# A streaming encoder step on eight cores: another order for the front part, with context loaded and normed by token halves

## The chip, the cores and the metric

The program runs on the eight cores of one Trainium2 chip. Every core runs the same program on its own 136 tokens, and no core waits for another. The metric is the device time of the slowest core, in microseconds (us).

## What is computed

One layer of an encoder: a norm, one wide projection into three branches (sparse attention with a top-k, a gated recurrence, attention to 256 memory tokens), a merge, an MLP. The change touches the norms at the front and the first products of them:

```
def rms_norm(x, gain):
    xf = x.astype(jnp.float32)
    y = xf * lax.rsqrt(jnp.mean(xf * xf, axis=-1, keepdims=True) + EPS)
    return (y * gain.astype(jnp.float32)).astype(x.dtype)
...
def memory_kv(mem, gain, w_mem_kv):
    bsz, n = mem.shape[:2]
    mk, mv = jnp.split(rms_norm(mem, gain) @ w_mem_kv, 2, axis=-1)
...
    h = rms_norm(x, lp['pre_mix_gain'])
    a_q, a_k, a_v, i_q, i_k, i_w, b_q, b_f, b_i, b_g, c_q, gates = split_projection(h, lp['w_in'], pos)
```

## The kernel before

Activations lie with the 1024 features as 8 groups of 128 partitions (KT = 8) and the tokens along the free dimension. A core holds three sets of tokens: x_own (its 136), mem (256 memory tokens) and the context c_raw (960 tokens: everything that its keys must cover, HALF = 480 per half). All is float32.

Weights come in slabs of 1 MiB (128 x 2048), one after another, into a ring of N_RAW = 4 buffers. SyncE (SP) issues every load of the front in one fixed order, and ahead of a slab waits until TensorE has finished the unit that used the slab four places earlier (load_slab, L515 to L519).

TensorE (PE) works through a list of units made by make_plan. Each unit writes one PSUM bank, and ScalarE (ACT) or VectorE (DVE) takes it out. The order of the units is the order on every engine: each engine's program walks through the same list and does its share at each unit. Units of the front are:

- own_ss, mem_ss, ctx_ss0, ctx_ss1 (L656): the sums of squares over the features, as products with a matrix of ones. ACT squares, ACT takes the root, DVE inverts it and scales the tokens (norm, context_norm).
- own units (L621): 256 weight columns against x_own, one slab each: iq0, iq1, q0, q1, q2, cq0, cq1, k0, and ik0 with half a slab.
- mk0, mk1 (L740) and mv0, mv1 (L747): memory keys and values, one slab each.
- context units (L611): 128 weight columns against one half of the context, in three passes of 8 products, because weights and context are split into a rounded part (w_hi, c_hi) and a remainder (w_lo, c_lo). The passes are c_hi by w_hi, c_lo by w_hi, c_hi by w_lo. ACT rounds, DVE and GpSimd (POOL) subtract. ik_c00 and ik_c01 are the indexer keys for half 0 and half 1; k_c00 to k_c11 the attention keys.

Before, the list begins own_ss, iq0, iq1, q0, q1, mem_ss, q2, mk0, mk1, mv0, ctx_ss0, ctx_ss1, mv1, cq0, cq1, ik0, k0, ik_c00, ik_c01, iw_p, v08, iw_s, k_c00, k_c01, k_c10, k_c11, and then the indexer's scores (first at L707). ctx_ss0 and ctx_ss1 stand side by side because all squares of the context are summed for the full 960 tokens (L1570). After own_ss's wait, keep_clock issues products of ones that nothing reads, 7 ahead of own_ss and 8 ahead of iq0.

Each logical float32 product shows up as two records in the profile, except those of the three-pass units.

c_sq lies in the memory of c_hi, and c_lo in that of c_raw; m_sq and mem lie in that of w_hi.

Of the kernel before, what the change touches and what calls it, by code (L numbers as in the profile page):

```python
# [29 lines left out]
KT = D_MODEL // P  # L30
# [49 lines left out]
def make_plan():  # L80
# [46 lines left out]
    context("ik", 0, s_ik, 1)  # L127
# [3 lines left out]
    context("k", 0, s_k, 2)  # L131
# [113 lines left out]
ROPES = [Rope(f"iq{j}", "iq", f"iq{j}", j, 0, "k0", "ik_c00") for j in range(2)]  # L245
# [169 lines left out]
def build(nc, io):  # L415
    with ExitStack() as ctx:
# [10 lines left out]
        S.hi_ctx, S.lo_ctx, S.lo_ctx_pool = sem("ctx_rounded"), sem("ctx_low_dve"), sem("ctx_low_pool")  # L427
# [25 lines left out]
        S.mem_summed = sem("mem_summed")  # L453
        S.x1_summed = sem("x1_summed")
# [54 lines left out]
def sync_program(sp, nc, io, b, S, taken, roped, bank):  # L509
# [31 lines left out]
    for s in range(8, N_SLAB):
        load_slab(s)
        if s == 8:
            load(b["rt_own"][:], io["rt_own_idx"], "rt_own_idx")
# [33 lines left out]
def tensor_program(pe, nc, io, b, S, taken, roped, bank):  # L578
# [53 lines left out]
    for n, u in enumerate(UNITS):  # L632
# [4 lines left out]
        if kind == "ss":  # L637
            sq = {"own": b["x_sq"], "ctx": b["c_sq"], "mem": b["m_sq"]}.get(u.which, b["sq"])
            if u.which == "own":
                pe.wait_ge(S.ones_set, 1)  # L640
                keep_clock(out, 7)
            if u.which == "ctx":
                pe.wait_ge(S.summed, KT - 1)
            elif u.which == "mem":
                pe.wait_ge(S.mem_summed, 3)
# [4 lines left out]
            ks = {"own": range(KT), "out": (0, 1, 6, 7), "y": (0, 1, 6, 7)}.get(u.which, (0,))  # L650
# [17 lines left out]
        elif kind == "ctx":  # L668
# [251 lines left out]
def scalar_program(act, nc, io, b, S, taken, roped, bank):  # L920
# [19 lines left out]
    def square_context(i):  # L940
        act.wait_ge(S.got[f"c_raw{i}"], 16)
        k = slice(2 * i, 2 * i + 2)
        A.activation(b["c_sq"][:, k, :], b["c_raw"][:, k, :], ACT.Square).then_inc(S.sq["ctx"], 1)

    def round_context(half):
        c = slice(half * HALF, (half + 1) * HALF)
        for i in range(4):
# [314 lines left out]
def pool_program(pool, nc, io, b, S, taken, roped, bank):  # L1262
# [71 lines left out]
def vector_program(dve, nc, io, b, S, taken, roped, bank):  # L1334
# [221 lines left out]
    for n, u in enumerate(UNITS):  # L1556
        src, kind = bank(n), u.kind

        if u.name == "q0":
            dve.wait_ge(S.sq["mem"], 1)  # L1560
            for i, k in enumerate((4, 2, 1)):
                V.tensor_tensor(b["m_sq"][:, 0:k, :], b["m_sq"][:, 0:k, :], b["m_sq"][:, k:2 * k, :], ALU.add).then_inc(S.mem_summed, 1)
# [317 lines left out]
```

## Time and profile before

| | us |
|---|---|
| three timed executions | 625.05, 646.43, 647.93 (median 646.43) |
| the profiled execution, its own time | 621.84 |
| its span on core 0, the slowest | 620.0 |
| spans of the eight cores | 617.7 to 620.0 |

| engine | busy us of 620.0 |
|---|---|
| PE | 605.0 |
| DVE | 315.4 |
| ACT | 166.6 |
| POOL | 83.5 |

A core's DMA engines moved 100.5 MB, most of it in 81 slabs of 1024 KB. The profile is of one execution; the engines' busy times are shares of its span on core 0. A busy TensorE is one that has products in flight, not one at its peak. In the timeline a row is a run of like instructions: start, length, engine, line, names, and in brackets the idle time ahead of it with what ended it.

### The profile page before, as it was taken

The page shows a single profiled execution, that of the slowest core. Times are in us where ns is not written, and L with a number is a line of the kernel's source. Part 1 is how long each engine was busy: PE and PEld are TensorE (multiplying, and loading weights), DVE is VectorE, ACT ScalarE, POOL GpSimd, SP SyncE. Part 2 cuts the span into 40 slices and gives each one's busy share as a digit, 9 for nine tenths or more (in the row PEclk, how much of TensorE's full clock was granted, in tenths as well). Part 3 has the DMA queues.
Part 4 walks back from the last instruction along what each step waited for, and adds up shares of the span by engine and source line. Part 5 has one row for each costly group of instructions (what it writes and reads, how often), then busy time and mean ns, then how long its engine had stood idle before and what let it go on. Part 6 is the DMA issues. An engine that isn't in the chain of part 4 may idle for free.

```text
span 620.0 us, 10531 instructions; the slowest of 8 cores (617.7 to 620.0 us)
## 1 busy us (share of the span) xinstructions
PE 605.0 (98%) x4516; PEld 566.5 (91%) x4516; DVE 315.4 (51%) x549; ACT 166.6 (27%) x302; POOL 83.5 (13%) x65
## 2 busy tenths in 40 slices
PE   7899999999999999999999999999999999999995
PEld 7887988699899889989989998999999999999995
DVE  3246984499899999952241517543132452210002
ACT  2243532562103203300243356455201311100000
POOL 1000422040306200530004003100000010000001
PEclk9999999999999999999999999999999999999998
DMA  8999702200040401001057434413488769987861
GB/s 244 323 328 327 243 10 74 108 8 20 9 168 1 162 3 69 31 39 66 4 178 261 149 135 154 187 70 135 172 278 289 251 239 301 324 279 274 288 247 37
DMA packets 18478, 100.50 MB, mean 162 GB/s; under 512 B 3296, under 2 KB 5440, under 8 KB 7936
## 3 DMA queue, kind: packets, MB, share of 16 engines
q1 hardware_dynamic: 15200, 94.56, 44.3%
q10 hardware_dynamic: 3232, 5.27, 2.6%
q8 instruction: 36, 0.59, 0.4%
q14 instruction: 10, 0.08, 0.0%
HBM read 96.40 MB, written 2.83 MB: 160 GB/s over the span
## 4 chain that ended last, share of the span: by engine, by line
PE 85%; DMA 8%; DVE 6%; ACT 0%; SPq 0%; issue 0%; DVEq 0%
PE ps L611 29%; PE ps L621 25%; PE ps L913 10%; DMA w_raw<-in_w 8%; PE ps L888 4%; DVE c_raw L1375 2%; PE ps L686 2%; PE ps L762 2%; PE ps L855 2%; PE ps L818 2%; PE ps L725 2%; PE ps L710 2%; PE ps L747 1%; DVE c_lo L1383 1%; DVE rs_ctx L1369 1%; PE ps L841 1%
## 5 line engine op out<-in xcount | busy, mean ns | idle before, releaser
L621 PEld LDWEIGHTS ps<-x_own,w_raw 128*128 128x128 f32 x944 | 111.0, 190 | 7.0 <-DMA w_raw<-in_w 3.8
L621 PE MATMUL ps<-x_own,w_raw 128*128 128x136 f32 x944 | 112.9, 280 | 3.0 <-DMA w_raw<-in_w 3.0
L621 PE MATMUL ps<-h,w_raw 128*128 128x136 f32 x512 | 60.0, 279 | 0.2 <-DVE h L1430 0.2
L621 PEld LDWEIGHTS ps<-h,w_raw 128*128 128x128 f32 x512 | 59.5, 190 | 0.5 <-DVE h L1430 0.4
L913 PE MATMUL ps<-u,w_raw 128*128 128x136 f32 x512 | 59.5, 279 | 0.0
L913 PEld LDWEIGHTS ps<-u,w_raw 128*128 128x128 f32 x512 | 59.4, 190 | 0.0
L1258 POOL TENSOR_TENSOR w_lo<-w_raw,w_hi 128x2048 fp32r<-128x2048 f32 (+1 forms) x9 | 39.9, 4436 | 91.5 <-ACT w_hi L935 62.5
L1484 DVE MAX8 m<-work 128x8 f32<-128x1024 f32 x31 | 38.0, 1225 | 0.9
L1486 DVE MATCH_REPLACE8 work<-m,work 128x1024 f32<-128x1024 f32 x30 | 36.3, 1209 | 0.0
L611 PE MATMUL ps<-w_hi,c_hi 128*128 128x256 f32 (+1 forms) x256 | 35.8, 281 | 0.0
L611 PE MATMUL ps<-w_lo,c_hi 128*128 128x256 f32 (+1 forms) x256 | 35.3, 279 | 0.0
L611 PE MATMUL ps<-w_hi,c_lo 128*128 128x256 f32 (+1 forms) x256 | 35.3, 279 | 0.0
L611 PE MATMUL ps<-c_hi,w_hi 128*128 128x480 f32 x144 | 34.9, 384 | 0.0
L611 PE MATMUL ps<-c_lo,w_hi 128*128 128x480 f32 x144 | 34.2, 380 | 0.1
L611 PE MATMUL ps<-c_hi,w_lo 128*128 128x480 f32 x144 | 34.2, 379 | 0.0
L611 PEld LDWEIGHTS ps<-w_hi,c_hi 128*128 128x128 f32 (+1 forms) x256 | 32.2, 181 | 0.3
L611 PEld LDWEIGHTS ps<-w_lo,c_hi 128*128 128x128 f32 (+1 forms) x256 | 32.1, 181 | 0.0
L611 PEld LDWEIGHTS ps<-w_hi,c_lo 128*128 128x128 f32 (+1 forms) x256 | 32.1, 181 | 0.0
L1032 ACT ACTIVATE f<-ps 128x480 f32<-128x480 f32 x12 | 6.5, 570 | 93.7 <-PE ps L717 57.7
L611 PEld LDWEIGHTS ps<-c_lo,w_hi 128*128 128x128 f32 x144 | 27.0, 188 | 4.6 <-DVE c_lo L1383 0.5
L611 PEld LDWEIGHTS ps<-c_hi,w_lo 128*128 128x128 f32 x144 | 27.1, 188 | 4.1
L611 PEld LDWEIGHTS ps<-c_hi,w_hi 128*128 128x128 f32 x144 | 26.7, 188 | 4.2 <-issue 0.3
(304 smaller groups left out, 844.1 us busy)
## 6 DMA issues: line engine op xcount, KB each, us to landing
w_raw<-in_w SPq DMA_DIRECT2D x81, 1024.0 KB, 6.0
c_raw<-in_x_ctx SPq DMA_DIRECT2D x4, 960.0 KB, 19.3
mem<-in_mem SPq DMA_DIRECT2D x1, 1024.0 KB, 18.4
rt<-in_rt_idx SPq DMA_DIRECT2D x2, 480.0 KB, 12.8
x_own<-in_x_own SPq DMA_DIRECT2D x1, 544.0 KB, 3.9
x_res<-in_x_own ACTq DMA_DIRECT2D x1, 544.0 KB, 6.6
w_raw<-in_w SPq DMA_DIRECT2D x1, 512.0 KB, 9.2
work<-in_visible SPq DMA_DIRECT2D x1, 512.0 KB, 8.7
```

What stands on the lines that cost most here:

```text
L611: last = pe.matmul(out, left(x, k), right(y, k), start=(j == 0 and n == 0), stop=(j == len(ks) - 1 and n == 2))
L621: last = pe.matmul(out[:, t * OWN:(t + 1) * OWN], w[:, k, t * P:(t + 1) * P], x(k), start=(first and k == ks[0]), stop=(final and k == ks[ ...
L686: last = pe.matmul(out[:, 0:256], b["x_own"][:, k, OWN_S:], w[:, k, :], start=(k == 0), stop=(k == KT - 1))
L710: last = pe.matmul(out[:, 0:u.n], b["iq"][r, u.h // 2, OWN_S:], b["ikT"][r, c0:c0 + u.n], start=True, stop=True)
L725: pe.matmul(out[:, d], b["kdtok"][:, i, d], b["bv"][:, i, d], start=(i == 1), stop=(i == len(TILES) - 1))
L762: last = pe.matmul(out[:, a * P:(a + 1) * P], k[:, c], q[:, c], start=True, stop=True)
L818: last = pe.matmul(out[:, 0:512], b["q"][:, j, OWN_S:], b["kT"][:, j // GROUP, KEYS_S + 512 * u.c:KEYS_S + 512 * (u.c + 1)], start=True, s ...
L888: last = pe.matmul(out[:, t * OWN:(t + 1) * OWN], w[:, k % KT, t * P:(t + 1) * P], y(k), start=(k == first), stop=(k == end - 1))
L913: last = pe.matmul(out[:, t * OWN:(t + 1) * OWN], w[:, k, t * P:(t + 1) * P], b["u"][:, KT * u.kg + k, :], start=(u.kg == 0 and t == 0 and ...
L1258: nc.gpsimd.tensor_tensor(b["w_lo"][:, s % N_RAW, 0:size], b["w_raw"][:, s % N_RAW, 0:size], b["w_hi"][:, no % N_HI, 0:size].bitcast(F32), ...
L1484: link(V.max(m8, x))
L1486: link(V.match_replace(left, m8, x, NEG))
```

## The change

- **Order of units.** Now own_ss, iq0, iq1, q0, q1, q2, cq0, mem_ss, cq1, mk0, mk1, ctx_ss0, mv0, mv1, ctx_ss1, ik0, k0, ik_c00, k_c00, ik_c01, iw_p, v08, iw_s, k_c01, k_c10, k_c11.
- **Loads.** x_own and mem come in two parts of four feature groups each. mem is issued behind slab 5. The context is loaded by token halves, each in two parts of four feature groups by 480 tokens: half 0 behind slab 8, half 1 behind slab 10. The rotation tables and the indexer's small weights move behind the slab of ik0.
- **Squares.** ACT squares the first four feature groups of x_own and DVE the other four; DVE then sums to one group, so own_ss is one product and not eight. mem is squared in two parts. Context squares are made and summed for each half apart.
- **c_lo.** DVE makes all four quarters of each half; POOL makes none. For half 0 it does so after it has summed half 1.
- **Other.** keep_clock issues 11 products ahead of own_ss. ACT issues the eight exchanges of iq0 and iq1 at mem_ss and not at k0. It rounds the slab of ik0 at ik0, and half 1 of the context at ik_c00.

```diff
@@ make_plan
     add("own_ss", "ss", "act", which="own", c0=0, n=OWN)
-    for name, j in (("iq", 0), ("iq", 1), ("q", 0), ("q", 1)):
+    for name, j in (("iq", 0), ("iq", 1), ("q", 0), ("q", 1), ("q", 2), ("cq", 0)):
         own(name, j)
     add("mem_ss", "ss", "act", which="mem", c0=0, n=N_MEM)
-    own("q", 2)
-    for name, j in (("mk", 0), ("mk", 1), ("mv", 0), ("mv", 1)):
-        if (name, j) == ("mv", 1):
-            for half in range(2):
-                add(f"ctx_ss{half}", "ss", "act", which="ctx", c0=half * HALF, n=HALF)
-        add(f"{name}{j}", name, "act", [slab(name, j)], j=j)
-    for j in range(2):
-        own("cq", j)
+    own("cq", 1)
+    for name, half in (("mk", 0), ("mv", 1)):
+        for j in range(2):
+            add(f"{name}{j}", name, "act", [slab(name, j)], j=j)
+        add(f"ctx_ss{half}", "ss", "act", which="ctx", c0=half * HALF, n=HALF)
...
-    context("ik", 0, s_ik, 1)
+    context("ik", 0, s_ik, 1, [(0, 0)])
+    context("k", 0, s_k, 2, [(0, 0)])
+    context("ik", 0, s_ik, 1, [(0, 1)])
...
-    context("k", 0, s_k, 2)
+    context("k", 0, s_k, 2, [(0, 1), (1, 0), (1, 1)])
@@ sync_program
+    def load_context(half):
+
+        for part in range(2):
+            k, c = slice(4 * part, 4 * part + 4), slice(half * HALF, (half + 1) * HALF)
+            load(b["c_raw"][:, k, c], io["x_ctx"][:, k, c], f"c_raw{2 * half + part}")
@@ tensor_program
-                keep_clock(out, 7)
+                keep_clock(out, 11)
             if u.which == "ctx":
-                pe.wait_ge(S.summed, KT - 1)
+                pe.wait_ge(S.summed, 4 * (u.c0 // HALF + 1))
...
-                pe.wait_ge(S.sq["own"], 1)
+                pe.wait_ge(S.own_summed, 3)
...
                     pe.wait_ge(S.lo_ctx, u.half + 1)
-                    pe.wait_ge(S.lo_ctx_pool, u.half + 1)
@@ pool_program
-        if u.name in ("cq0", "k0"):
...
-            G.tensor_tensor(b["c_lo"][:, 0:2, c], b["c_raw"][:, 0:2, c], b["c_hi"][:, 0:2, c].bitcast(F32),
-                            ALU.subtract).then_inc(S.lo_ctx_pool, 1)
@@ vector_program
+    def sum_context(half):
+        c = slice(half * HALF, (half + 1) * HALF)
+        for i in range(1, 4):
+            dve.wait_ge(S.sq["ctx"], 4 * half + i + 1)
+            V.tensor_tensor(b["c_sq"][:, 0:2, c], b["c_sq"][:, 0:2, c], b["c_sq"][:, 2 * i:2 * i + 2, c],
+                            ALU.add).then_inc(S.summed, 1)
+            dve.wait_ge(S.summed, 4 * half + i)
+        V.tensor_tensor(b["c_sq"][:, 0, c], b["c_sq"][:, 0, c], b["c_sq"][:, 1, c], ALU.add).then_inc(S.summed, 1)
...
             context_inverse(u, 0)
             context_scale(0)
+            sum_context(1)
+            context_low(0)
             return
         context_inverse(u, 1)
-        context_low(0)
         context_scale(1)
         context_low(1)
```

SP's queue holds the loads of the front. Before, from its start up to the slab of mv1 (w_raw rows are slabs, c_raw the context):

```order
L513 DMA x_own<-in_x_own 128x1088
L513 DMA gains<-in_gains 128x40
L519 DMA w_raw<-in_w 128x2048 x3
L513 DMA mem<-in_mem 128x2048
L519 DMA w_raw<-in_w 128x2048
...
L519 DMA w_raw<-in_w 128x2048 x2
L513 DMA c_raw<-in_x_ctx 128x1920
L519 DMA w_raw<-in_w 128x2048
L513 DMA c_raw<-in_x_ctx 128x1920 x2
L519 DMA w_raw<-in_w 128x2048
L513 DMA c_raw<-in_x_ctx 128x1920
```

And now, the same place up to the half slab of ik0:

```order
L514 DMA x_own<-in_x_own 128x544 x2
L514 DMA gains<-in_gains 128x40
L520 DMA w_raw<-in_w 128x2048 x4
L514 DMA lgt<-in_lgt 128x12
L520 DMA w_raw<-in_w 128x2048 x2
L514 DMA mem<-in_mem 128x1024 x2
L520 DMA w_raw<-in_w 128x2048 x3
L514 DMA c_raw<-in_x_ctx 128x4x480 x2
L520 DMA w_raw<-in_w 128x2048 x2
L514 DMA c_raw<-in_x_ctx 128x4x480 x2
L520 DMA w_raw<-in_w 128x1024
```

Slab 3 (q1) now stands ahead of mem, six slabs stand ahead of mem and nine ahead of the first context load; behind the last row come 1.85 MB of small loads and then the slab of k0.

On VectorE the context's norm stands before as

```order
L1570 TENSOR_TENSOR c_sq<-c_sq 128x960 x7
L1369 RECIPROCAL rs_ctx<-rs_ctx 128x480
L1375 SCALAR_TENSOR_TENSOR c_raw<-c_raw,gains,rs_ctx 128x480 x8
L1369 RECIPROCAL rs_ctx<-rs_ctx 128x480
L1383 TENSOR_TENSOR c_lo<-c_raw,c_hi 128x2x480 x3
L1375 SCALAR_TENSOR_TENSOR c_raw<-c_raw,gains,rs_ctx 128x480 x8
L1383 TENSOR_TENSOR c_lo<-c_raw,c_hi 128x2x480 x3
```

and now as

```order
L1388 TENSOR_TENSOR c_sq<-c_sq 128x2x480 x3
L1391 TENSOR_TENSOR c_sq<-c_sq 128x480
L1367 RECIPROCAL rs_ctx<-rs_ctx 128x480
L1373 SCALAR_TENSOR_TENSOR c_raw<-c_raw,gains,rs_ctx 128x480 x8
L1388 TENSOR_TENSOR c_sq<-c_sq 128x2x480 x3
L1391 TENSOR_TENSOR c_sq<-c_sq 128x480
L1381 TENSOR_TENSOR c_lo<-c_raw,c_hi 128x2x480 x4
L1367 RECIPROCAL rs_ctx<-rs_ctx 128x480
L1373 SCALAR_TENSOR_TENSOR c_raw<-c_raw,gains,rs_ctx 128x480 x8
L1381 TENSOR_TENSOR c_lo<-c_raw,c_hi 128x2x480 x4
```

The sums of half 1 now stand between the scaling of half 0 and its c_lo, and two more c_lo subtractions stand on VectorE.

## Rows read from the trace of the kernel before

**Rows 1.** Timeline of PE, core 0: start, length, engine, line, names, count, idle ahead.
```profile
10.45 11.39 PE L621 MATMUL ps<-x_own,w_raw 128*128 128x136 f32 x96 [0.76 <-DMA w_raw<-in_w]
24.09 3.97 PE L621 MATMUL ps<-x_own,w_raw 128*128 128x136 f32 x32 [2.26 <-DMA w_raw<-in_w]
27.90 0.59 PE L656 MATMUL ps<-m_sq,ones 128*128 128x256 f32 x2
...
32.26 13.98 PE L740 MATMUL ps<-mem,w_raw 128*128 128x256 f32 x64
47.15 7.14 PE L747 MATMUL ps<-w_raw,mem 128*128 128x256 f32 x32 [0.92 <-DMA w_raw<-in_w]
54.21 1.85 PE L656 MATMUL ps<-c_sq,ones 128*128 128x480 f32 x4
55.90 7.07 PE L747 MATMUL ps<-w_raw,mem 128*128 128x256 f32 x32
62.80 13.14 PE L621 MATMUL ps<-x_own,w_raw 128*128 128x136 f32 x112
75.69 1.99 PE L611 MATMUL ps<-c_hi,w_hi 128*128 128x480 f32 x8
...
114.17 1.52 PE L707 MATMUL ps<-ikT,iqs 64*64 64x192 f32 x16
```

**Rows 2.** Waits of PE from 130 us to the end: the longest.
```profile
PE ps L888 <- DMA w_raw<-in_w: 0.7, 1, 0.7
```

**Rows 3.** Windows, core 0: busy us per engine, granted clock, DMA share, GB/s.
```profile
30.00:60.00 30.00, 29.08 (x141) 24.70 (x141) 16.46 (x22) 11.95 (x12) 0.00 (x0) 1.00 1.00 327
```

**Rows 4.** Chain that ended last, 60 to 120 us: start, length, what.
```profile
83.16 3.76 PE ps L611 x16
...
93.19 21.05 PE ps L611 x96
```

**Rows 5.** Timeline of ACT, core 0.
```profile
21.53 1.91 ACT L977 ACTIVATE m_sq<-mem 128x2048 f32<-128x2048 f32 x1 [2.96 <-DMA mem<-in_mem]
```

**Rows 6.** Timeline of DVE, core 0.
```profile
43.44 4.74 DVE L1570 TENSOR_TENSOR c_sq<-c_sq 128x960 f32<-128x960 f32 x4 [0.60 <-ACT c_sq L943]
...
56.05 3.15 DVE L1369 RECIPROCAL rs_ctx<-rs_ctx 128x480 f32<-128x480 f32 x1 [1.99 <-ACT rs_ctx L1003]
59.24 5.12 DVE L1375 SCALAR_TENSOR_TENSOR c_raw<-c_raw,gains,rs_ctx 128x480 f32<-128x480 f32 x8
...
67.46 3.29 DVE L1383 TENSOR_TENSOR c_lo<-c_raw,c_hi 128x960 fp32r<-128x960 f32 x3
70.67 9.23 DVE L1375 SCALAR_TENSOR_TENSOR c_raw<-c_raw,gains,rs_ctx 128x480 f32<-128x480 f32 x8
...
83.03 4.58 DVE L1358 TENSOR_TENSOR lmx<-lgt 128x6 f32<-128x6 f32 x1
```

**Rows 7.** Timeline of POOL, core 0.
```profile
72.38 2.48 POOL L1258 TENSOR_TENSOR w_lo<-w_raw,w_hi 128x1024 fp32r<-128x1024 f32 x1 [5.57 <-PE ps L621]
74.83 2.67 POOL L1292 TENSOR_TENSOR c_lo<-c_raw,c_hi 128x960 fp32r<-128x960 f32 x1
82.99 4.59 POOL L1258 TENSOR_TENSOR w_lo<-w_raw,w_hi 128x2048 fp32r<-128x2048 f32 x1 [5.49 <-ACT w_hi L935]
```

**Rows 8.** Timeline of PE, core 1.
```profile
6.84 3.99 PE L656 MATMUL ps<-x_sq,ones 128*128 128x136 f32 x16 [1.38 <-ACT x_sq L968]
...
12.87 15.24 PE L621 MATMUL ps<-x_own,w_raw 128*128 128x136 f32 x128
```

**Rows 9.** DMA issues, 90 to 100 us: count, KB, us from issue to landing.
```profile
rt<-in_rt_idx SPq DMA_DIRECT2D x1, 480.0 KB, 3.5
...
rt_own<-in_rt_own_hd SPq DMA_DIRECT2D x1, 34.0 KB, 2.0
```

**Rows 10.** DMA view, 54 to 66 us.
```profile
DMA packets 1466, 3.44 MB, mean 287 GB/s; under 512 B 354, under 2 KB 866, under 8 KB 1260
```

**Rows 11.** Windows, core 1.
```profile
6.80:10.60 3.80, 3.76 (x16) 3.76 (x17) 0.00 (x0) 1.28 (x1) 0.00 (x0) 1.00 0.92 282
```

More of the change, by code:

```diff
@@ L242, in __init__ @@
         self.name, self.what, self.source, self.j, self.t, self.moved, self.turned = name, what, source, j, t, moved, turned
-ROPES = [Rope(f"iq{j}", "iq", f"iq{j}", j, 0, "k0", "ik_c00") for j in range(2)]
+ROPES = [Rope(f"iq{j}", "iq", f"iq{j}", j, 0, "mem_ss", "ik_c00") for j in range(2)]
 ROPES += [Rope("ik_own", "ik_own", "ik0", 0, 0, "ik_c00", "ik_c01"), Rope("ik_c0", "ik_c", "ik_c00", 0, 0, "ik_c00", "ik_c01"),
@@ L938, in load, with square_context, round_context @@
         act.dma_start(dst, src).then_inc(S.got[name], 16)
[L940 to L945, printed above, removed]
+    def square_context(half, i):
+        act.wait_ge(S.got[f"c_raw{2 * half + i // 2}"], 16)
+        k, c = slice(2 * i, 2 * i + 2), slice(half * HALF, (half + 1) * HALF)
+        A.activation(b["c_sq"][:, k, c], b["c_raw"][:, k, c], ACT.Square).then_inc(S.sq["ctx"], 1)
+    def round_context(half, pairs=range(4)):
         c = slice(half * HALF, (half + 1) * HALF)
-        for i in range(4):
+        for i in pairs:
             k = slice(2 * i, 2 * i + 2)
@@ L973, in scalar_program @@
         src, kind = bank(n), u.kind
-        if u.name == "q0":
-            act.wait_ge(S.got["mem"], 16)
-            A.activation(b["m_sq"][:], b["mem"][:], ACT.Square).then_inc(S.sq["mem"], 1)
+        if u.name == "cq0":
+            for part in range(2):
+                k = slice(4 * part, 4 * part + 4)
+                act.wait_ge(S.got[f"mem{part}"], 16)
+                A.activation(b["m_sq"][:, k, :], b["mem"][:, k, :], ACT.Square).then_inc(S.sq["mem"], 1)
         if u.name == "mk1":
-            for i in range(3):
-                square_context(i)
+            for i in range(4):
+                square_context(0, i)
         if u.name == "mv0":
-            square_context(3)
-        if u.name == "cq0":
-            round_context(0)
+            square_context(1, 0)
+            square_context(1, 1)
+            round_context(0, [0])
+            square_context(1, 2)
+            square_context(1, 3)
+            round_context(0, [1, 2, 3])
+        if u.name == "ik0":
             round_slab(S_IK)
-        if u.name == "ik0":
+        if u.name == "ik_c00":
             round_context(1)
@@ L1379, in context_low @@
         c = slice(half * HALF, (half + 1) * HALF)
-        for i in range(1, 4):
+        for i in range(4):
             k = slice(2 * i, 2 * i + 2)
@@ L1557, in vector_program @@
         src, kind = bank(n), u.kind
[L1559 to L1562 removed]
+        if u.name == "own_ss":
+            sq, x = b["x_sq"], b["x_own"]
+            dve.wait_ge(S.got["x_own1"], 16)
+            link(V.tensor_tensor(sq[:, 4:8, :], x[:, 4:8, :], x[:, 4:8, :], ALU.mult))
+            dve.wait_ge(S.sq["own"], 1)
+            for i, k in enumerate((4, 2, 1)):
+                V.tensor_tensor(sq[:, 0:k, :], sq[:, 0:k, :], sq[:, k:2 * k, :], ALU.add).then_inc(S.own_summed, 1)
+                dve.wait_ge(S.own_summed, i + 1)
+        if u.name == "mem_ss":
+            sq = b["m_sq"]
+            for i, (to, of, n) in enumerate(((0, 2, 2), (4, 6, 2), (0, 4, 2), (0, 1, 1))):
+                dve.wait_ge(S.sq["mem"], 1 if i == 0 else 2)
+                V.tensor_tensor(sq[:, to:to + n, :], sq[:, to:to + n, :], sq[:, of:of + n, :], ALU.add).then_inc(S.mem_summed, 1)
                 dve.wait_ge(S.mem_summed, i + 1)
@@ L1566, in vector_program @@
         if u.name == "mk1":
-            for k in range(1, KT):
-                dve.wait_ge(S.sq["ctx"], k // 2 + 1)
-                V.tensor_tensor(b["c_sq"][:, 0, :], b["c_sq"][:, 0, :], b["c_sq"][:, k, :], ALU.add).then_inc(S.summed, 1)
-                dve.wait_ge(S.summed, k)
-        if u.name == "cq0":
+            sum_context(0)
+        if u.name == "ik_c00":
             forget_shares()
```

56 lines of the change are left out of this document (25 added, 31 removed).

## The prediction, made before the changed kernel ran

> **What bounds the kernel now.** The first view is PE's busy time: 605.0 of 620.0 us, so only what lengthens or shortens PE's own row can move the end. The second is PE's timeline [rows 1]. It shows one unbroken row of products with three holes at the front: PE starts on the first weights at 10.45 after 0.76 us of waiting for slab 0, waits 2.26 us for slab 3 (q1) until 24.09, and 0.92 us for slab 7 (mv0) until 47.15. The third is the waits behind 130 us: the longest is 0.7 us [rows 2]. So the scores' first row, at 114.17 on core 0, fixes the end: 620.0 - 114.17 = 505.8 us follow whatever happens ahead, and the device time is 1.8 us more than the span (621.84 against 620.0). I therefore work out when L707 starts afterwards.
>
> Two things feed the front. The DMA queue is full: 327 GB/s at a DMA share of 1.00 from 30 to 60 us [rows 3], which is 3.2 us per slab of 1.049 MB, while an own unit takes PE (75.69 - 62.80) / 3.5 = 3.68 us [rows 1]. Context and mem loads come on top, and they make the holes. The other is DVE's chain over the context, which ends at the second pass of ik_c01: in the chain of waits that pass starts at 83.16 and the four k units at 93.19, 21.05 / 4 = 5.26 us each [rows 4]. From 75.69 to 83.16 the four passes ahead took 7.47 us, where 4 x 5.26 / 3 = 7.0 would do.
>
> **Arrivals.** Before, slab 3 landed at 24.09, behind x_own, slabs 0 to 2 and mem. Now mem stands behind slab 5, so slab 3 is a slab's time earlier (20.9), slab 4 lands at 24.1, 5 at 27.3, mem at 30.5, 6, 7, 8 at 33.7, 36.9, 40.1, context half 0 (1.97 MB) at 46.1, 9 and 10 at 49.3 and 52.5, half 1 at 58.5, ik0's half slab at 60.1, 1.85 MB of small loads at 65.8, and k0's slab at 69.0. By the same rule slab 7 before (24.09 plus 7.14 MB) should have come at 45.9 and came at 47.15, so each of these may be 1.2 us late. SP's waits for ring buffers come earlier than these times (slab 12's, the end of mk1, is near 52), so the queue doesn't run dry. SP's issues do not set an arrival either.
>
> **PE afterwards, core 0.** Start 10.45: the row says that slab 0 released it, and the same bytes stand ahead of it, so the shorter norm of x_own is costed at nothing; slab 0 is its cover. Without that cover it would be worth up to 0.8 us. Three own units to 21.83 (10.45 + 11.38), three more at 3.68 to 32.9, with slab 3 0.9 us ahead of need and the others more. mem lands 30.5, its second half is squared in 1.0 us (half of 1.91 [rows 5]), and three sums over 1280 elements at 4.74 / 3840 us each plus three short hand-overs take 1.7 us [rows 6]: 33.2, up to 34.4 with the late landing. I take 33.4: a **new wait of 0.5 us**. mem_ss 0.59, cq1 3.68: mk0 at 37.7, mk pair 13.97 (32.26 to 47.15 - 0.92), ctx_ss0 at 51.6. Half 0 is there at 46.1 to 47.3; two squares and the last two sums need some 3.7 us more, 49.8 to 51.0, so ctx_ss0 doesn't wait. It takes 0.85 (half of 55.90 - 54.21), mv0 and mv1 13.96 (7.06 and 6.90), ctx_ss1 0.85: 67.3. ik0 1.84: 69.1. k0's slab is there at 69.0 to 70.2: a **second new wait, 0 to 1.1, taken as 0.5**. k0 ends at 73.3; ik_c00, k_c00 and the first pass of ik_c01 take 7 x 1.75 = 12.3: **85.6**.
>
> **DVE afterwards.** From ctx_ss0 at 51.6: 1.84 us to the inverse (54.21 to 56.05), 3.19, scaling half 0 5.12 give 61.8; sums of half 1, 3 x 1.19 + 0.6 = 4.2, give 65.9, ahead of ctx_ss1 at 66.4 by only 0.5; c_lo of half 0, four at 1.07 (3.21 / 3, 67.46 to 70.67), 70.2; inverse 3.2, 73.4; scaling half 1; c_lo 4.3. The scaling is the doubtful term. Alone it takes 5.12; the second one before took 9.23, while POOL worked from 72.38 to 77.5 [rows 7]. Now POOL no longer makes c_lo, but its split of k0's slab (4.59 us) starts when k0 ends, 73.3, just in the scaling. By the scaling's ratio, 4.1 lost in 5.1, that costs 3.7; by the row at 83.03, where a sum of 6 elements took 4.58 us under that very split, 4.6. I take 4.2: 82.7, and with c_lo **87.0**.
>
> The Trainium skill (GPSIMD Engine Reference, section 1, Specifications) says that GpSimd and VectorE share their SBUF interfaces, and that VectorE instructions with two SBUF inputs contend. Taken as a full stop for each such instruction it gives 5.12 + 4.59 and puts c_lo at 87.4; by the ratio of the scaling row it is 86.5. The trace bears out both within 0.9 us.
>
> So the second pass of ik_c01 starts at 87.0, **a wait of 1.4 us** on c_lo where PE alone would be at 85.6. What stands behind it is all of PE. From there before, 83.16 to 114.17 was 31.0; one k unit now lies ahead of it, 5.26: L707 at 112.75. Moved past by this are ACT's eight exchange issues of iq (now at mem_ss, between two banks that wait for nothing) and the load of the rotation tables, whose first user comes after c_lo; both at nothing, covered by eight PSUM banks and by the three k units, 15.8 us, between ik_c01 and L707.
>
> **The sum.** 112.75 against 114.17 is -1.4: removed 2.26 + 0.92 of holes and 0.5 of ik passes, added 0.5 + 0.5 + 1.4, with roundings. Span 618.6, device **620.4** against the profiled 621.84. The other cores have the same three steps, and end within 2.3 us of each other before. The timed executions read 625.05, 646.43 and 647.93: the program's own spread is some fifteen times this change, and the profiled execution lies 4% below their median. The sum is made in the profiled execution's terms.
>
> **Bounds.** Below: none of the three new waits, 84.6 for the pass, L707 at 110.3 and device 618.0. Cores whose x_own lands late start at 12.87 [rows 8]; they gain up to 2 us, but core 0 does not. Above: the context now moves in pieces of 1920 B. The nearest rows: a load in pieces of 3840 B alone, 480 KB in 3.5 us with 2.0 for a load of 34 KB, is 1.5 us for 0.49 MB, full rate [rows 9]; and the stretch with the small loads, 1466 packets in 12 us on 16 engines, 0.131 us each at most [rows 10]. I take full rate. At 0.131 us the 2048 pieces take 16.8 us and not 12.0: half 1 lands at 63.3 to 64.5, ctx_ss1 starts near 68, k0 near 75, the pass near 91, L707 near 117: device 624.6. Each late landing of 1.2 lies within this. Nothing here gives more than a third of the 2% (12.4 us) that a measurement of this kernel can tell from no change.
>
> **The rivals.**
> - *All waits gone* (chance 0.2): the c_lo chain is hidden, since POOL's split starts late or blocks less. For it: 1.4 us is a small difference of two long sums. Against it: DVE has no gap from ctx_ss0 on. Device 618 to 619.
> - *The context loads are slower* (0.18): the pieces of 1920 B. 622 to 625, slower than before, by the bound above. It decides as soon as a piece costs 0.117 us (3 us over 2048 pieces on 16 engines), against 0.094 at 327 GB/s.
> - *TensorE's clock* (0.07): on core 1 PE sat idle for 1.38 us ahead of own_ss, and its 16 records took 3.99 us, 0.25 each, against 0.12 for those of its own units, though the granted clock reads 1.00 there, the 2.4 GHz level [rows 11]. The first keep_clock now ends near 6.4, and own_ss may wait until 8 where x_own lands late; then eight more products of ones run at 0.24 and end near 12. iq0 starts 1.5 us later than slab 0 allows; PE then reaches mem_ss at 34.4 without the wait there. Device 621 to 622.
> - *A fixed price per load* (0.03): x_own and mem now come as two loads each. The lone small load took 2.0 us [rows 9]; if each extra load cost the queue that, mem would land 4 us later, L707 near 116, device 624. Against it: the queue runs at a share of 1.00 with loads of 0.5 MB and less in it. The Trainium skill (DMA: Bandwidth & Descriptors, Bandwidth, Measured) advises loads of 1 MiB or more for three quarters of the peak. The lone load of 480 KB, at full rate once it runs, doesn't bear that out here.
> - *Slower by over 2%* (0.03): a piece of 1920 B at 0.22 us or more, so that half 1 lands 16 us late. No row is near.
> - The likeliest, 620.4, keeps 0.47; 0.02 is left for a gain of over 2% from something that no row shows.
>
> **How the numbers follow.** The cases with a cause in the front lie between 617.5 and 625; that is the forecast's own range. A median of a few timed executions can come out near 625 or near 647, as it did before, so the upper end is put at 646.5 (the median of before); the point stays where the trace puts it. Faster by over 2%: 0.02. Slower by over 2%: 0.03. Within: 0.95, all the rest.
>
> **What would show it.** On core 0: no hole ahead of q1 and mv0; a hole of 0 to 1.5 ahead of mem_ss, ended by DVE m_sq; one ahead of k0, ended by DMA; one in L612, ended by DVE c_lo; the second scaling of the context near 9 us; half 1 landing near 59; L707's row at 112 to 113. It would be wrong if iq0 started after 12, if ctx_ss0 or ctx_ss1 waited for c_sq, or if PE had a new hole behind 120 us.

## The result, and the profile after

| | before | changed |
|---|---|---|
| ratio of the times, both kernels timed side by side on one chip | 1 | 1.003 [1.0018, 1.0042] |
| the profiled execution's own time | 621.84 | 624.88 |
| span of the slowest core | 620.0 (core 0) | 623.0 (core 1) |
| L707 starts, mean over the eight cores | 113.41 | 115.00 |
| L707 starts, latest core | 114.17 (core 0) | 117.83 (core 1) |

The changed kernel is slower by about 1.9 us (0.003 of 622; the interval is 1.1 to 2.6 us). The forecast was 1.4 us faster. Both lie inside 2%, but the interval leaves out every gain. Every kernel also has slower executions, in which some cores show a lower granted clock; the ratios are made from the others alone, and where too few of those exist no ratio is given.

TensorE's timeline on core 1, now the slowest (columns as in [rows 1]):

```profile
11.28 22.51 PE L622 MATMUL ps<-x_own,w_raw 128*128 128x136 f32 x192 [0.77 <-DMA w_raw<-in_w]
34.54 0.70 PE L657 MATMUL ps<-m_sq,ones 128*128 128x256 f32 x2 [0.75 <-DVE m_sq L1581]
35.47 3.94 PE L622 MATMUL ps<-x_own,w_raw 128*128 128x136 f32 x32 [0.23 <-DMA w_raw<-in_w]
39.49 14.05 PE L740 MATMUL ps<-mem,w_raw 128*128 128x256 f32 x64
53.47 1.04 PE L657 MATMUL ps<-c_sq,ones 128*128 128x480 f32 x2
54.35 13.98 PE L747 MATMUL ps<-w_raw,mem 128*128 128x256 f32 x64
68.16 0.97 PE L657 MATMUL ps<-c_sq,ones 128*128 128x480 f32 x2
68.97 2.02 PE L622 MATMUL ps<-x_own,w_raw 128*128 128x136 f32 x16
74.64 5.53 PE L622 MATMUL ps<-x_own,w_raw 128*128 128x136 f32 x32 [3.66 <-DMA w_raw<-in_w]
79.91 1.98 PE L612 MATMUL ps<-c_hi,w_hi 128*128 128x480 f32 x8
...
92.12 1.91 PE L612 MATMUL ps<-c_lo,w_hi 128*128 128x480 f32 x8
...
117.83 0.38 PE L707 MATMUL ps<-ikT,iqs 64*64 64x192 f32 x2
```

Against [rows 1], which is core 0, the holes of 2.26 us ahead of q1 and 0.92 us ahead of mv0 are gone: 192 records, six units, run unbroken, and so do mv0 and mv1. Three things are new: 0.75 us ahead of mem_ss, 3.66 us ahead of k0, and k0 itself, whose 32 records take 5.53 us where those of cq1 take 3.94. The forecast was made for core 0, so that core stands beside the slowest one, step by step:

| starts of | forecast | core 0 | core 1 | core 1 later by | what was added on core 1 since the line above |
|---|---|---|---|---|---|
| iq0 | 10.45 | 11.44 | 11.28 | 0.8 | slab 0 lands later |
| mem_ss | 33.4 | 34.81 | 34.54 | 1.1 | wait 0.75, taken as 0.5 |
| mk0 | 37.7 | 39.05 | 39.49 | 1.8 | 0.23 for slab 6, longer rows |
| ctx_ss0 | 51.6 | 52.96 | 53.47 | 1.9 | |
| k0 | 69.6 | 71.45 | 74.64 | 5.0 | wait 3.66, taken as 0.5 |
| ik_c00 | 73.3 | 75.15 | 79.91 | 6.6 | k0 takes 5.3, taken as 3.7 |
| second pass of ik_c01 | 87.0 | 88.39 | 92.12 | 5.1 | no wait, taken as 1.4 |
| L707 | 112.75 | 114.22 | 117.83 | 5.1 | |

The chain of work that ended last on core 1 begins its last branch at k0's slab (start, length, what):

```profile
60.99 0.99 SPq L514
61.98 0.04 issue
62.02 12.48 DMA w_raw<-in_w
74.50 0.14 issue
74.64 5.53 PE ps L622 x32
80.17 15.61 PE ps L612 x72
```

Before, no load stood in the chain behind 60 us; the branch was PE alone from 83.16 on [rows 4]. SP's own timeline on core 1 shows what it did ahead of that slab (start, length of the issue or issues):

```profile
46.67 2.69 SPq L520 DMA_DIRECT2D w_raw<-in_w  x1
49.40 1.53 SPq L514 DMA_DIRECT2D rt_own<-in_rt_own_idx  x1
...
52.39 2.21 SPq L514 DMA_DIRECT2D ikT<-in_cache_ik  x2
54.65 0.68 SPq L514 DMA_DIRECT2D kT<-in_cache_k  x1
...
57.45 2.14 SPq L514 DMA_DIRECT2D state_s<-in_state  x1
59.63 1.31 SPq L514 DMA_DIRECT2D pick<-in_pick  x1
60.99 0.99 SPq L514 DMA_DIRECT2D head_gain<-in_head_gain  x1
62.02 6.66 SPq L520 DMA_DIRECT2D w_raw<-in_w  x3
```

The eleven small loads cost SP 12.6 us, 49.40 to 62.02, for 1.85 MB. k0's slab goes out at 62.02 (59.3 to 61.1 on the other seven cores), ten us behind the 52 at which the prediction took the ring buffer for free. It lands at 74.5. The DMA view shows how much had moved when it landed:

```profile
DMA packets 6702, 22.16 MB, mean 298 GB/s; under 512 B 1201, under 2 KB 3953, under 8 KB 4977
```

That is the line for 0 to 74.5 us; 22.04 MB of it are SP's loads, the rest ACT's exchanges and loads of instructions. All of SP's loads up to and with k0's slab make 20.5 MB (12.5 slabs, x_own, mem, the context, the small loads). So 1.5 MB of the slabs behind it, 5 us of the queue at 314 GB/s, went ahead of its last piece. On core 7, the one without this hole, it landed at 70.6, with 1.0 MB of later slabs moved. This was so before, too: when slab 7 landed on core 0, SP's queue had moved 14.05 MB, against 12.97 up to and with it.

Windows of core 1 around k0, and of core 6 around cq1 (columns as in [rows 3]):

```profile
70.60:74.60 4.00, 0.38 (x4) 0.18 (x2) 4.00 (x3) 1.93 (x5) 2.22 (x1) 0.98 0.96 305
74.60:79.90 5.30, 5.26 (x32) 5.29 (x33) 5.26 (x9) 1.84 (x1) 0.12 (x1) 0.69 0.26 110
79.90:90.00 10.10, 10.10 (x50) 8.79 (x49) 8.68 (x10) 4.53 (x6) 4.64 (x1) 1.00 0.02 4
```

```profile
35.30:41.20 5.90, 5.90 (x34) 5.72 (x35) 4.12 (x7) 0.47 (x1) 0.00 (x0) 0.71 1.00 307
```

The granted clock (seventh number) reads 0.69 in the window of k0 and 1.00 behind it: part of that window was at the lower of the two levels. PE had stood idle for 3.66 us ahead. On core 6, where mem_ss waited 2.00 us, cq1 runs at 0.71 in the same way and takes 5.15 us.

The other cores' holes ahead of k0 are 0.98, 2.11, 2.27, 1.01, 1.91, 1.15 and none (cores 0, 2 to 7). Core 0, for which the forecast was made, has both new waits:

```profile
71.45 3.94 PE L622 MATMUL ps<-x_own,w_raw 128*128 128x136 f32 x32 [0.98 <-DMA w_raw<-in_w]
88.39 2.02 PE L612 MATMUL ps<-c_lo,w_hi 128*128 128x480 f32 x8 [0.88 <-DVE c_lo L1381]
```

Its L707 at 114.22 is where it was before, 114.17.

VectorE on core 1, to be laid beside [rows 6]:

```profile
58.43 5.12 DVE L1373 SCALAR_TENSOR_TENSOR c_raw<-c_raw,gains,rs_ctx 128x480 f32<-128x480 f32 x8
63.47 3.54 DVE L1388 TENSOR_TENSOR c_sq<-c_sq 128x960 f32<-128x960 f32 x3
...
75.07 5.12 DVE L1373 SCALAR_TENSOR_TENSOR c_raw<-c_raw,gains,rs_ctx 128x480 f32<-128x480 f32 x8
81.51 7.66 DVE L1381 TENSOR_TENSOR c_lo<-c_raw,c_hi 128x960 fp32r<-128x960 f32 x4 [1.32 <-ACT c_hi L950]
```

and POOL:

```profile
80.31 4.64 POOL L1264 TENSOR_TENSOR w_lo<-w_raw,w_hi 128x2048 fp32r<-128x2048 f32 x1 [5.59 <-PE ps L622]
```

The second scaling takes 5.12 us and not 9, since k0 ended late and POOL's split came behind it; the split then falls on c_lo, 7.66 us for four subtractions where the rate of [rows 6] would give 4.3. On the other seven cores the split falls in the scaling, as forecast; on core 0:

```profile
74.56 9.50 DVE L1373 SCALAR_TENSOR_TENSOR c_raw<-c_raw,gains,rs_ctx 128x480 f32<-128x480 f32 x8
```

### The profile page after: what moved, and what is told of

Same layout as the page of the kernel before. It is cut to its first block, busy times and chain, and to the rows that moved or that the text cites. A ratio compares the mean times of both kernels' runs of the same rounds, so it can differ in the third digit from the quotient of the medians.

```text
span 623.0 us, 10528 instructions; the slowest of 8 cores (618.7 to 623.0 us)
## 1 busy us (share of the span) xinstructions
PE 606.1 (97%) x4510; PEld 568.3 (91%) x4510; DVE 314.4 (50%) x557; ACT 167.0 (27%) x307; POOL 78.6 (13%) x63
## 4 chain that ended last, share of the span: by engine, by line
PE 89%; DMA 5%; SPq 3%; DVE 1%; ACT 0%; issue 0%; DVEq 0%
PE ps L612 30%; PE ps L622 28%; PE ps L913 10%; DMA w_raw<-in_w 5%; PE ps L888 5%; PE ps L686 2%; SPq L514 2%; PE ps L762 2%; PE ps L855 2%; PE ps L818 2%; PE ps L725 2%; PE ps L710 2%; PE ps L740 1%; PE ps L841 1%; PE ps L717 1%; PE ps L698 0%
## 5 line engine op out<-in xcount | busy, mean ns | idle before, releaser
L622 PEld LDWEIGHTS ps<-x_own,w_raw 128*128 128x128 f32 x944 | 112.6, 192 | 9.0 <-issue 6.8
L622 PE MATMUL ps<-x_own,w_raw 128*128 128x136 f32 x944 | 114.4, 282 | 4.7 <-DMA w_raw<-in_w 4.7
## 6 DMA issues: line engine op xcount, KB each, us to landing
work<-in_visible SPq DMA_DIRECT2D x1, 512.0 KB, 13.7
```

The lines of the kernel that those rows point to most:

```text
L622: last = pe.matmul(out[:, t * OWN:(t + 1) * OWN], w[:, k, t * P:(t + 1) * P], x(k), start=(first and k == ks[0]), stop=(final and k == ks[ ...
```

## The experiments

"Hole" is an idle time of PE. "Small loads" are the eleven behind ik0's slab. Each trace is of one execution, and the front differs from one to the next: iq0 starts at 10.4 to 11.0 in the mean of the cores in kernels that are alike up to there. So beside L707 the texts give the time from ik0's start to L707, which leaves that out.

**Small loads behind k0's slab.** From the changed kernel:

```diff
-        if s == S_IK:
+        if s == S_IK + 1:
```

(at both places in sync_program.)

> The changed kernel with its eleven small loads (1.85 MB) issued behind the slab of k0 and no longer ahead of it; nothing else differs. Theory 1 (the loss is k0's slab, which comes late because these loads stand ahead of it in the queue): the hole ahead of k0 (0 to 3.7 us by core in the changed kernel) is gone on every core, k0's 32 records take 3.7 us and not up to 5.3, L707 starts at 113 to 114.5 on all cores, and c_lo becomes the only wait of ik_c01, 1 to 2 us; ratio to the kernel before 0.998 to 1.000. Theory 2 (the pieces of 1920 B make the context itself late): the hole ahead of k0 shrinks by what the small loads take, but ctx_ss0 and ctx_ss1 set the end; ratio stays 1.002 to 1.004. Theory 3 (c_lo is what counts): L707 moves by less than 0.5 us on the slowest core, ratio 1.002 to 1.003.

Measured: 1.0013 [0.9993, 1.0032]. Core 1:

```profile
66.73 5.72 PE L622 MATMUL ps<-x_own,w_raw 128*128 128x136 f32 x48
...
83.33 1.98 PE L612 MATMUL ps<-c_hi,w_hi 128*128 128x480 f32 x8 [0.50 <-ACT c_hi L950]
86.47 2.02 PE L612 MATMUL ps<-c_lo,w_hi 128*128 128x480 f32 x8 [1.17 <-DVE c_lo L1381]
```

ik0 and k0 now run in one row of 48 records on every core, and L707 starts at 112.29 on this core instead of 117.83. In exchange, the c_hi and c_lo waits appear, 0.50 and 1.17, hidden until then behind the late slab. The same kernel run again (no ratio; its one execution to compare took 623.74) showed both on all eight cores, with L707 at 113.50 in the mean and 115.29 at the latest. From ik0's start to L707 it is 45.6 us on every core, where the changed kernel has 46.4 in the mean and 48.9 on core 1, and the kernel before 44.0. So the hole went as the first theory says, but the ratio isn't in its 0.998 to 1.000, and its interval overlaps that of the changed kernel: the late slab alone is not shown to be the loss.

**Only six tiny loads behind it** (w_iw, both ikT, ident, pick, head_gain: 0.17 MB; the other 1.68 MB stay ahead):

```diff
         if s == S_IK:
-            for r in range(2):
-                load(b["ikT"][r * IDX_D:(r + 1) * IDX_D, 0:PAST], io["cache_ik"], "cache_ik")
...
+        if s == S_IK + 1:
+            load(b["w_iw"][:], io["w_iw"], "w_iw")
+            for r in range(2):
+                load(b["ikT"][r * IDX_D:(r + 1) * IDX_D, 0:PAST], io["cache_ik"], "cache_ik")
```

> The changed kernel with only the six smallest of the eleven small loads (0.17 MB, weights of the indexer, indexer cache, identity, pick, head gain) behind the slab of k0; 1.7 MB stay ahead of it. If the bytes ahead of k0's slab make it late: it lands 0.5 us earlier, the hole ahead of k0 stays at 1 to 3 us, ratio 1.002 to 1.003. If SP's issuing makes it late (eleven issues took from 49.4 to 62.0 us on the slowest core, the slab being issued behind them at 62.0): SP reaches the slab near 56, it lands 3 us or more earlier, the hole is gone as with all eleven moved, ratio 1.000 to 1.001.

Measured: 1.0022 [1.0012, 1.0031]. SP on core 6:

```profile
53.74 0.70 SPq L514 DMA_DIRECT2D state_s<-in_state  x1
54.94 0.33 SPq L520 DMA_DIRECT2D w_raw<-in_w  x1
55.31 1.50 SPq L514 DMA_DIRECT2D w_iw<-in_w_iw  x1
56.86 2.73 SPq L514 DMA_DIRECT2D ikT<-in_cache_ik  x2
```

k0's slab goes out at 52.6 to 54.9 instead of 59.3 to 62.0, and lands at 68.9 in the mean of the cores instead of 72.2 (issue plus the time to landing, core by core). The hole is gone on seven cores of eight. But the six loads are not what makes these 3.3 us. At 47 us, before the first of the small loads goes out, SP's queue had moved 14.20 MB in the mean of the cores here and 13.71 in the changed kernel: 0.49 MB, 1.5 us. The kernel of the next experiment has the changed kernel's loads in the changed kernel's order, and its queue was as far as here. Core 1 at 47 us, the changed kernel and then that one:

```profile
DMA packets 3406, 13.66 MB, mean 291 GB/s; under 512 B 592, under 2 KB 1676, under 8 KB 2188
DMA packets 3493, 14.25 MB, mean 303 GB/s; under 512 B 603, under 2 KB 1691, under 8 KB 2203
```

Its k0 slab, issued at 58.6 in the mean and thus 5.0 us later than here, landed at 69.7 in the mean, 0.8 us later than here. The six loads hold 0.17 MB, 0.5 us of the queue at its rate. So, as far as one trace of each can tell, they cost little more than their bytes, and neither their number nor the time of the slab's issue is seen to set the landing.

**Eight products of ones ahead of k0:**

```diff
+            if u.name == "k0":
+                keep_clock(out, 8)
```

> The changed kernel with eight products of ones (16 records, 1.95 us at full clock) ahead of k0, which nothing reads. They fill the hole ahead of k0. If the fall of the clock behind that hole is worth having (k0's 32 records took 5.3 us and not 3.7 on two of eight cores, with the granted clock at 0.69 there): k0 takes 3.7 us on all cores, the slowest core gains up to 1.6 us, and cores with a hole under 2 us lose up to 1; ratio 1.001 to 1.003. If the clock is only incidental: ratio 1.003 to 1.005.

Measured: 1.0020 [1.0011, 1.0030], an interval that overlaps the changed kernel's. The hole is filled with 1.95 us of products; k0 takes 3.87 us on every core and L707 comes at 113.43 in the mean, the latest 114.77. Of the 1.6 us in the mean against the changed kernel, 0.95 were there at ik0's start, ahead of the added products. From there to L707 it is 45.7 us on every core, against 46.4 in the mean and 48.9 on core 1. The products put k0 1.8 us behind ik0's end everywhere; the slab itself, landing at 68.5 to 70.9, would have made holes of 0 to 1.1 here. So no k0 is slow behind a filled hole, and what the filling is worth to the time isn't shown.

**The own norm as before** (x_own in one load, ACT squares all, eight products, 7 keep-clock products), the rest as changed:

```diff
-                pe.wait_ge(S.own_summed, 3)
+                pe.wait_ge(S.sq["own"], 1)
...
```

> The changed kernel with the norm of x_own as before: one load, all squares on ACT, eight products for own_ss, keep_clock 7. If the shared squares are hidden by the arrival of slab 0, as I had it: iq0 starts at 10.2 to 11.5 on most cores, but at 12.5 where x_own lands late and the clock falls, as before; ratio 1.002 to 1.005, like the changed kernel. If the shared squares are worth something: iq0 starts 1 to 2 us later on all cores and the ratio is 1.004 to 1.006. If they cost something (two loads ahead of slab 0): iq0 starts 0.5 us earlier, ratio 1.001.

Measured: 1.0029 [1.0015, 1.0043], the ratio of the changed kernel. Three cores start iq0 at 12.1 to 12.8, as three did before, where the changed kernel has none behind 11.51; those three then wait less at mem_ss. The own norm's part is worth nothing that the ratio shows.

**The kernel before with its context loads cut in two** (pieces of 1920 B, everything else as it was):

```diff
+        for half in range(2):
+            c = slice(half * HALF, (half + 1) * HALF)
+            load(b["c_raw"][:, 2 * i:2 * i + 2, c], io["x_ctx"][:, 2 * i:2 * i + 2, c], f"c_raw{i}")
...
```

> The kernel before with each of its four context loads cut into two by token halves, at the same places of the queue: the same bytes in pieces of 1920 B instead of 7680 B, and four issues more on SP. Theory 2 (small pieces are dear): at 0.131 us a piece the context takes 4.8 us more, the hole ahead of mv0 grows from 0.9 to 3 to 5 us and ctx_ss waits; ratio 1.003 to 1.008. Theory 1: pieces of 1920 B cost nothing that can be seen; hole ahead of mv0 within 1 us of before, ratio 0.999 to 1.001.

Measured: 1.0013 [1.0001, 1.0025]. On core 1 mv0's hole is 1.53 and ctx_ss0's 0.37; on core 0 they are 0.55 and 1.57. The price is 0.8 us (the interval is 0.1 to 1.6), and how much of it the four more loads make isn't told apart. In the changed kernel the pieces show no price: from 40 to 60 us its eight cores moved 313 to 335 GB/s, 323 in the mean, against 320 to 331, mean 325, before.

**k_c10 ahead of ik_c01** too, on top of the small loads behind k0's slab, so that DVE has 5.2 us more for c_lo:

```diff
-    context("k", 0, s_k, 2, [(0, 0)])
+    context("k", 0, s_k, 2, [(0, 0), (1, 0)])
...
```

> The same kernel as the one with the small loads behind k0's slab and k_c10 ahead of ik_c01, timed again. Theory: with the hole ahead of k0 and both waits on half 1 gone, L707 starts at 111 to 112 on every core of a die at full clock, against 112.8 to 114.2 before and 113.7 to 117.8 in the changed kernel; ratio to the kernel before 0.996 to 0.999. Rival (the later stages eat it, since ik_c01's rotation and the small loads come later): L707 early but a new hole behind it, ratio 1.000 or more.

Measured: 0.9986 [0.9977, 0.9995], faster than both kernels. (A first run of this kernel gives no ratio: all its executions took 641.9 to 645.4.) From ik0's start to L707 it is 43.4 us on every core, and no c_lo hole is left. On six cores L707 comes at 110.7 to 111.8. On cores 4 and 6 it comes at 113.44 and 113.12, for this reason (core 6, then core 1):

```profile
11.25 24.18 PE L622 MATMUL ps<-x_own,w_raw 128*128 128x136 f32 x192 [1.93 <-DMA w_raw<-in_w]
```

```profile
10.16 22.60 PE L622 MATMUL ps<-x_own,w_raw 128*128 128x136 f32 x192 [0.67 <-DVE x_own L1427]
```

After an idle time of 1.93 us the same 192 records take 1.6 us more, as behind the holes above.

**mem a slab earlier** on top of that (`if s == 5` becomes `if s == 4`):

> As the kernel with small loads behind k0's slab and k_c10 ahead of ik_c01, and mem issued behind slab 4, no longer behind slab 5. If mem's arrival is what mem_ss waits for: its hole of 0.65 to 1.7 us goes, since mem lands 3.2 us earlier; slab 5 lands 3.2 us later, near 31.5, and cq0 wants it at 30, so a hole of 1 to 2 us ahead of cq0 takes its place; ratio 0.997 to 1.000, no better than without.

Measured: 0.9989 [0.9976, 1.0003]. mem_ss no longer waits, but cq0 now waits 0.4 to 2.0 us for slab 5; on core 4, with 2.02 us, its 32 records take 5.64. Mean of L707 111.58, against 111.56 without it: the hole is only at another unit.

**The order of the k units alone, in the kernel before** (k_c00 ahead of ik_c01):

> The kernel before with one part of the change alone: k_c00 ahead of ik_c01. Before, ik_c01 waited some 0.5 us for c_lo of half 1. Theory: that part takes the wait away and costs nothing there, since half 1 was finished 2 us after half 0; ratio 0.998 to 1.000. Rival: the indexer's keys come 5 us later and something at the scores waits; ratio over 1.000.

Measured: no ratio. The trace of core 1:

```profile
81.00 1.97 PE L614 MATMUL ps<-c_hi,w_hi 128*128 128x480 f32 x8 [1.93 <-ACT w_hi L938]
...
85.57 1.99 PE L614 MATMUL ps<-c_hi,w_lo 128*128 128x480 f32 x8 [0.88 <-POOL w_lo L1261]
```

The move alone makes two new holes, 2.8 us together, because ACT and POOL split k0's slab too late for it; core 7 has the same two, 1.92 and 0.88. On cores 4 to 7, where the granted clock was 0.990 to 0.996, the spans are 620.0 to 622.1, against 617.7 to 619.8 before. The changed kernel has neither hole.

**Twelve keep-clock products ahead of iq0 instead of eight**, on the kernel of 0.9986:

> The kernel with the small loads behind k0's slab and k_c10 ahead of ik_c01, with 12 products of ones ahead of iq0 instead of 8. There, on two of eight cores PE was idle for 1.9 to 2.1 us ahead of iq0 and its next 192 records took 24.2 us and not 22.5. If that is the clock falling behind the idle stretch: the longer filling keeps it up, all cores take 22.5 us, the slowest core gains 1.5 us; ratio 0.996 to 0.998. If the late slab is the cause and not the clock: no row of 24.2 fewer, ratio as without, 0.998 to 0.999.

> The kernel of e10_k_first_keep12, timed again: small loads behind k0's slab, k_c00 ahead of ik_c01, keep-clock products ahead of iq0 raised from 7 to 12. Theory (the changed order's gain is real, lost to the late slab of k0 and to the clock behind holes): L707 starts at 110.5 to 111.7 on all eight cores, none with 24 us for the 192 records behind iq0, ratio to the kernel before 0.995 to 0.998. Rival (the front's gain is taken back behind L707, at the exchange with the other cores): L707 as early, but the rest behind it over 507 us and the ratio 0.999 to 1.001.

(The second text says "from 7" and names k_c00; it is from 8, and k_c10 is moved too.) Measured: no ratio for the first run, whose one execution to compare took 621.04. The second has 620.33, 620.53 and 620.88 against a single 623.36 of the kernel before, whose comparable executions spread from 620.9 to 623.6 elsewhere; that it is faster is likely, by how much isn't shown. No core has 24 us for the six units any more, and L707 comes at 111.06 and 111.21 in the mean. But on core 4 of the second run own_ss waited 1.93 us, the twelve products of ones (24 records) took 4.42 us, and iq0 started at 12.77: there the slow stretch only fell on the filling.

In the second run L707 is at 111.14 on core 1, yet that core's span is 617.9, so 506.8 us follow, not 505.8. TensorE's waits behind 130 us there:

```profile
PE ps L888 <- DMA w_raw<-in_w: 1.6, 1, 1.6
```

This is [rows 2], grown from 0.7 (core 0) to 1.6: a core that comes earlier waits longer for the same slab. Core 6 loses as much in another way:

```profile
440.00:460.00 20.00, 19.62 (x156) 19.56 (x156) 4.52 (x11) 1.48 (x2) 0.00 (x0) 0.91 0.58 204
```

156 records in the window where core 1 has 172, at a granted clock of 0.91. In the profile of before no core shows this; in the others one to five cores do.

L707's start and the ratio, side by side (before, ik0's start is taken as that of cq0 and two own units of 3.68 us; the ratio of "all small loads behind it" is from its first run, the times are from the second):

| kernel | L707, mean | latest | from ik0's start, mean | ratio |
|---|---|---|---|---|
| before | 113.41 | 114.17 | 44.0 | 1 |
| changed | 115.00 | 117.83 | 46.4 | 1.0030 |
| own norm as before | 114.81 | 115.66 | 46.1 | 1.0029 |
| before, context in pieces | 114.00 | 114.71 | 44.0 | 1.0013 |
| products of ones ahead of k0 | 113.43 | 114.77 | 45.7 | 1.0020 |
| tiny loads behind k0's slab | 113.59 | 115.90 | 45.6 | 1.0022 |
| all small loads behind it | 113.50 | 115.29 | 45.6 | 1.0013 |
| and k_c10 first | 111.56 | 113.44 | 43.4 | 0.9986 |
| and mem a slab earlier | 111.58 | 113.80 | 43.4 | 0.9989 |

## Why the prediction was right and wrong

Right were the bound (PE, and L707's start), the end of the holes at q1 and mv0, the new holes and who ends each, the own norm at nothing, and an effect far below 2%. The sign was wrong. The changed kernel starts ik0 0.8 us earlier than the kernel before (68.63 against 69.40 in the mean) and loses 2.4 us from there to L707. By the prediction's steps:

- **k0's slab, the step that failed.** "k0's slab is there at 69.0 to 70.2", with a wait of "0 to 1.1, taken as 0.5". It landed at 70.6 to 74.5, 72.2 in the mean, and PE waited 0 to 3.66 us, above 1.1 on five cores. Two sizes were off. The sum starts from the landing of slab 3 before, when SP's queue had moved 6.47 MB, and at 327 GB/s it has 21.2 MB by 69.05. The cores had 20.65 in the mean and core 1 20.30, which is 1.6 and 2.7 us. And a slab lands with its last piece, when part of the later slabs has moved: 0.65 MB at slab 3 before, which the sum carries along, but 0.8 to 1.5 MB at k0's slab, another 1.5 us in the mean and 2.7 on core 1. The Trainium skill (DMA: Bandwidth & Descriptors, Queues, rings and completion order, and Why a DMA increments its semaphore by 16 and not by 1) says that one load is split over up to 16 engines, each with a ring of its own, and that only with all of them in has it landed. The 22.04 MB moved at core 1's landing agree.
- **Why that slab was late.** The ground given, "SP's issues do not set an arrival either", is not contradicted: an issue 5.0 us earlier came with a landing 0.8 us earlier, 0.5 of it bytes. In part the late landing was bad luck: half of the missing bytes were missing at 47 us, ahead of the first small load, and with the same loads in the same order the slab landed at 71.1 to 72.8 in the own-norm kernel and at 68.5 to 70.9, nearly as forecast, in the one with products of ones. Why the queue is faster in one execution than in another stays open.
- **What that step is worth.** On core 1 the late slab and the slow k0 behind it cost 3.3 us (48.9 against 45.6 from ik0's start to L707), in the mean only 0.8, since a late slab hides the waits on half 1. With it in time the kernel is still not shown to be faster than before (1.0013 [0.9993, 1.0032]). The sign turned only when the waits on half 1 went too.
- **The holes taken away.** The prediction works on core 0 and says "The other cores have the same three steps". They have not. Before, the hole ahead of q1 stood on five cores (2.26, 2.13, 1.91, 1.63, 1.35) and the one ahead of mv0 on four (0.92, 0.57, 0.99, 0.75); core 1's row from iq0 to q1 is unbroken [rows 8]. Cores 1, 3, 4 and 7 had L707 at 112.75 to 113.00 already, where the forecast put core 0 afterwards. So ik0, forecast 2.9 us earlier on core 0 (70.16 to 67.3), came 0.8 us earlier in the mean. Cores 1, 2 and 4, which had started at 12.5 to 12.9, did not gain the "up to 2 us": their L707 went from 112.80, 113.94 and 112.79 to 117.83, 115.72 and 113.95.
- **PE's clock behind a hole.** Own units were costed at 3.68 us everywhere. Behind idle times of 2.1 us and more, k0 took 5.5 to 5.6 us on two cores, and cq1 5.15 on a third behind 2.00. This rival was priced at own_ss and iq0 alone (0.07); it struck at k0 and mem_ss. With the hole itself it makes the slowest core.
- **The wait on c_lo.** Forecast 1.4. It measured 0.70 to 0.88 on cores 0, 4 and 6, nothing on four cores with a late k0, and 1.16 with 0.50 for c_hi ahead of it on core 7, where k0 was in time. ACT's rounding of half 1 was not in the forecast; the two together make 1.66, on all eight cores once the small loads are moved. The conflict of POOL with VectorE is of the size taken, 4.2: the scaling took 9.45 to 9.51 instead of 5.12 on seven cores, 4.3 to 4.4 more. On core 1 POOL's split reaches 3.44 us into c_lo (81.51 to 84.95), and the four subtractions took 7.66 instead of 4.3, 3.4 more. The rule of the Trainium skill that the prediction cites (GPSIMD Engine Reference, section 1, Specifications), read as a full stop for instructions with two SBUF inputs, gives just that on core 1. On core 0, where POOL's split of 4.85 us lies inside the scaling, it gives 0.5 us more than the 4.38 measured.
- **mem_ss.** Forecast 0.5, measured 0.65 to 1.08 on six cores, and 1.73 and 2.00 on two. iq0's start, taken as 10.45, spread from 10.22 to 11.51.
- **"505.8 us follow whatever happens ahead."** 504.8 to 507.8 did, core by core, in the profiles above. An earlier core waits longer at L888, and some cores lose up to 2 us to the clock near 450 us. In the best kernel with an interval L707 gained 1.85 us in the mean and 0.7 on the latest core, and 0.9 reached the time.
- **Pieces of 1920 B.** Taken at full rate, and 323 GB/s against 325 shows no more than 1%. The rival of slower context loads gave the time that came (622 to 625), but for another cause: all that ctx_ss0 and ctx_ss1 waited for c_sq was 0.25 us, on core 5. The remark that the lone load of 480 KB "doesn't bear that out" leaves out 2.0 of its 3.5 us; over all of them it moved 0.49 MB at 140 GB/s.

With the small loads and k_c10 moved, the changed kernel is faster than the one before, and L707 comes 3.4 us earlier in the mean than without these moves, 3.0 of it behind ik0's start. So the loss lay at k0 and at the two waits on half 1, and on the slowest core in the clock behind the hole. The runs change the two places together or the first alone, never the second alone.

## What to carry to other kernels

Before a hole is priced, look for it on every core: here three of eight did not have the larger one, and a sum for the core that had it promised too much. A running sum of bytes tells when a slab could be there, not when it is: add what earlier slabs show of later bytes moved at their landing, here 0.7 to 1.5 MB or 2 to 5 us, and keep small loads behind a slab with little slack if their users allow it. The time is that of the slowest of eight cores, so price each new wait by its worst landing and add the slower products that can follow a hole of two microseconds. Taking one wait away can uncover the next: look behind it. And before two traces are compared at one place, compare them ahead of it. Last, a gain at the front is only a gain if no later load comes at its own time: look for the next such wait, here L888.

## What the runs showed of the hardware that was not expected

- An issue of a small load on SP took 0.5 to 2.2 us where the transfer queue was full (two loads of 32 KB: 2.21 us, and 2.73 in another kernel). The run of eleven took 12.6 us. A slab's issue took from 0.33 us (at 54.94 in one of the experiments) to 2.69 (at 46.67), so it isn't a matter of the load's size alone. The slab behind the run was not shown to land later for it.
- A slab issued at 62.02 took 12.5 us to land with the 16 engines at a share of 0.98 to 1.07, and 1.5 MB behind it had moved by then. Before, 0.65 and 1.08 MB had moved ahead of the last pieces of slabs 3 and 7.
- With the same loads in the same order, SP's queue had moved 13.7 MB at 47 us in one execution and 14.2 in another (means of eight cores), 1.5 us at its rate.
- Behind idle times of PE of 1.9 to 3.7 us the same products cost 1.2 to 1.7 us more, with the granted clock at 0.69 and 0.71 in the two windows shown. This did not happen behind every such hole: k0 ran at its usual length after 2.27 us (core 3) and after 2.79 us (core 6 of the own-norm kernel).
